# Eight cache copies in each MLP in place of twelve and four: when GpSimd starts the window copies of a two-layer decoder step

## The chip, the cores and the metric

The kernel runs on one core of a Trainium2 chip. The time is the device time of one execution in microseconds (us), and a time for a kernel is the median of several executions. Besides those there is one execution recorded by the hardware profiler, and every row below comes from it. The engines are TensorE (PE in the rows, its weight loads PEld), VectorE (DVE), ScalarE (ACT), GpSimd (POOL) and SyncE (SP). SP and POOL issue DMA transfers here, each on a queue of its own: SP's is q1, POOL's is q0.

## The reference, cut to what matters

One inference step of a two-layer decoder for a prompt of 512 tokens and 8 sample sequences of one token, all in float32. D_MODEL is 1024, the hidden width of the MLP is 4096.

```
layer 0: h += [dilated window attention | gated linear attention](rms_norm(h)) @ w_out
         h += sq_relu_mlp(rms_norm(h), w_up[0], w_down[0])
layer 1: h += ssd_mixer(rms_norm(h))
         h += sq_relu_mlp(rms_norm(h), w_up[1], w_down[1])
y = rms_norm(h)

def sq_relu_mlp(h, w_up, w_down):
    u = jnp.maximum(h @ w_up, 0)
    return (u * u) @ w_down

keep = min(A_BUF, k_all.shape[1])          # 2048
return mix @ w_out, k_all[:, -keep:], v_all[:, -keep:], gla_new
```

The last line is what the change is about. Of each of the 8 sample sequences the key window and the value window (2048 rows of 512 floats, 4 MB each) are returned moved up by one row: rows 1 to 2047 of the cache, and the new token's row at the end. The 16 windows are 64 MB that no engine computes with.

## The kernel before

The 520 columns (512 prompt tokens, 8 samples) stay in SBUF, feature-major. Weights stream in as **units** of 128 partitions x 1024 floats (512 KB) through a ring of 8 slots: SP loads unit w into slot w modulo 8 as soon as TensorE has finished unit w - 8. TensorE counts finished units in the semaphore `units_multiplied`, for which SP waits before each load and GpSimd before each cache copy.

Each MLP takes 64 units (`U_UP0` and `U_UP1` are the counts at which the two begin). It multiplies 2x2 blocks with seven products in place of eight, so a step of the MLP is a **quad**: seven products over the blocks of one pair of units (up projection, `quad` with one `w`) or of two pairs (down projection). A quad adds 2 or 4 to `units_multiplied` at its end, all at once. The MLP runs in two chunks: 8 up quads (units 0 to 16), 4 down quads (16 to 32), again 8 up quads (32 to 48) and 4 down quads (48 to 64). The place where the first chunk's last down quad is followed by the second chunk's first up quad, at 32 units done, is called the **turn** below.

Three of the seven products take sums of weight blocks, which VectorE makes from a pair of units with `sum_weights` (four additions, from line 1823 on), for the pair w + 2 in the middle of up quad w:

```
outs(n, w + 1, hid[:, f, 2], hid[:, f, 1], hid[:, f, 5], lambda: sum_weights(base, w + 2), nothing,
     nothing)
```

VectorE works strictly in order. In `outs` it first reads one PSUM bank (line 1863), then does `sum_weights`, then reads two more banks (lines 1866 and 1869), and TensorE may not start the third product of the next quad (ORDER is 1, 6, 5, 7, 2, 3, 4) before line 1866 has read its bank. In front of its first addition `sum_weights` waits for the loads of both units of its pair. The pair that the turn's first up quad sums is loaded only after the last down quad has released its slots, about 8 us before VectorE asks for it; in other up quads the load has two quads' time.

The cache copies are 64 transfers from HBM to HBM of 1 MB each (a window in 4 pieces, PIECES = 4; the last piece one row less), issued by GpSimd's queue one after the other with `cache_copy(units_done)`: it waits for that count of units and issues the next piece. The keys' 8 windows come first, then the values'. Nobody reads their results; GpSimd waits for all 64 at the very end of the program. Between the two groups of copies GpSimd's queue holds the transfers of layer 1's mixer.

Of the kernel before, what the change touches and what calls it, by code (L numbers as in the profile page):

```python
# [25 lines left out]
NB = 8  # L26
# [49 lines left out]
U_UP0 = U_OUT0 + DC  # L76
# [3 lines left out]
U_UP1 = U_OUT1 + DC * (CI // D)  # L80
# [31 lines left out]
PIECES = 4  # L112
# [37 lines left out]
def build(nc, A):  # L150
    ctx = ExitStack()
    with ctx:
        sems = {}

        def sem(name):
            if name not in sems:
                sems[name] = ctx.enter_context(nc.semaphore(name))
            return sems[name]
# [4 lines left out]
        def flat(ap):  # L163

            names = "abcd"[:len(ap.shape) - 1]
            return ap.rearrange(f"p {' '.join(names)} -> p ({' '.join(names)})")
# [205 lines left out]
        def _(sp):  # L372
# [40 lines left out]
            for high, (cols, _) in enumerate(MATMULS):  # L413
                for first, end, scaled in ((0, 2, "y_scaled_vector"), (Y_SHARE, DC, "y_scaled_pool"),
                                           (2, Y_SHARE, "y_scaled_vector")):
                    own = Y_SHARE if scaled == "y_scaled_vector" else DC - Y_SHARE
                    sp.wait_ge(sem(scaled), high * own + (end if scaled == "y_scaled_vector" else own))
                    sp.dma_start(A["y"][:, first:end, cols], hn[:, first:end, cols]).then_inc(sem("y_written"), 16)
                    parts += 1
# [3 lines left out]
        def _(pool):  # L423
            copy_sent = [0]

            def cache_copy(units_done):


                kind, b = COPIES[copy_sent[0] // PIECES]
                low = copy_sent[0] % PIECES * (WIN // PIECES)  # L430
                high = min(low + WIN // PIECES, WIN - 1)
                copy_sent[0] += 1
                if units_done:
                    pool.wait_ge(units_multiplied, units_done)
                src = A["cache_" + kind][b, low + 1:high + 1].rearrange("t d -> (t d)")
                dst = A["win_" + kind][b, low:high].rearrange("t d -> (t d)")
                pool.dma_start(dst, src).then_inc(caches_written, 16)
# [30 lines left out]
            for gp in range(GP):  # L468
# [9 lines left out]
                pool.dma_start(A["gla1"][gp], gs0[:]).then_inc(sem("gla_state_out"), 16)  # L478
                pool.wait_ge(sem("gla_chained"), gp + 1)
                pool.dma_start(A["pgla"][gp], gst[:, NCH]).then_inc(sem("gla_prompt_out"), 16)  # L480
            for n in range((2 * NB - 4) * PIECES):
                cache_copy(U_UP0 + 5 * n // PIECES)

            pool.wait_ge(units_multiplied, U_SSD)

# [38 lines left out]
            pool.wait_ge(sem("conv_kept"), 2 * CG)  # L524
            pool.dma_start(A["pconv"], flat(pconv[:])).then_inc(sem("layer1_out"), 16)
            pool.dma_start(A["sconv"], flat(sconv[:])).then_inc(sem("layer1_out"), 16)
            for n in range(4 * PIECES):
                cache_copy(U_UP1 + 3 * n)

            pool.wait_ge(hn_ready, HN_BEFORE[4] + DC)  # L530
            for high, (cols, _) in enumerate(MATMULS):
# [10 lines left out]
        def _(pe):  # L542
# [37 lines left out]
            def norm(r, banks=B[4:6]):  # L580

                pe.wait_ge(squares_added, (r + 1) * DC)
                for bank, (cols, _) in zip(banks, MATMULS):
                    mm(bank[:, 0:cols.stop - cols.start], ones, rstd[:, cols], start=True, stop=True).then_inc(
                        norm_summed, 1)
# [518 lines left out]
            for bank, (cols, _) in zip(B[6:8], MATMULS):  # L1104
                for k in range(DC):
                    rows = slice(k % 4 * CH_ALL, k % 4 * CH_ALL + CH_ALL)
                    x = mm(bank[rows, 0:LO], wdt[:, k, :], hn[:, k, cols], start=k < 4, stop=k >= DC - 4,
                           skip_group_check=True)
# [1292 lines left out]
```

## Time and profile before

| | us |
|---|---|
| median of 3 runs | 1778.42 (1776.77 to 1781.15) |
| profiled execution, first to last instruction (its span; the page gives no other time for it) | 1773.2 |
| PE busy | 1699.4 (96%) |
| DVE busy | 1029.2 (58%) |
| ACT busy | 389.5 (22%) |
| POOL busy | 128.7 (7%) |
| first MLP, units 0 to 64 | about 365 to 763 |
| second MLP | about 1354 to 1748 |

The span lies 5.2 us under the median of the unprofiled runs, and the two are not the same clock: a change in the span is carried over to the median as a difference. In the table busy time is the union of an engine's instructions; issuing a DMA is not counted. A row of the views names the line of the source, the engine, the tile written and the tiles read, how many there were, and, in square brackets, how long the engine had been idle before and which instruction or transfer ended that wait.

### The profile page before, as it was taken

To read this page: it belongs to the slowest core of one execution; us is meant where nothing else is said; L and a number is where in the kernel's file an instruction comes from. 1 tells how busy PE (TensorE), PEld (TensorE's weight loads), DVE (VectorE), ACT (ScalarE), POOL (GpSimd) and SP (SyncE) were. 2 spreads that over 40 slices of the span, in tenths; PEclk is the share of its full clock that TensorE was granted. 3 is DMA by queue.
4 is the path that set the end of the run, shared out by engine and by line. 5 is a ranking of instruction groups with operands and counts; after the bars stand their busy time and mean duration, and the time that the engine had idled before them with its cause. 6 is when DMAs were issued, how large, how long until landed. Compare 5 with 4: busy or idle time off the path is not lost.

```text
span 1773.2 us, 22727 instructions
## 1 busy us (share of the span) xinstructions
PE 1699.4 (96%) x8350; PEld 1441.8 (81%) x8350; DVE 1029.2 (58%) x1916; ACT 389.5 (22%) x956; POOL 128.7 (7%) x205
## 2 busy tenths in 40 slices
PE   8999988999999999999999999999999999999994
PEld 6777667778888888877888888888888888888883
DVE  6556855465534554466788776677433554444454
ACT  2322021123100220013324432344001320023100
POOL 1001300000000000001101110111000000000001
PEclk9999989999999999999999999799999999999997
DMA  8213621165466655523333343244032432353211
GB/s 305 66 60 104 195 88 38 39 212 191 189 236 233 255 202 190 214 68 125 146 134 108 134 145 134 66 152 179 38 131 95 155 131 107 131 190 148 90 48 48
DMA packets 50640, 244.63 MB, mean 138 GB/s; under 512 B 7832, under 2 KB 11096, under 8 KB 45424
## 3 DMA queue, kind: packets, MB, share of 16 engines
q1 hardware_dynamic: 37776, 124.07, 20.5%
q0 software_dynamic: 12624, 119.21, 17.5%
q8 instruction: 58, 0.95, 0.2%
q14 instruction: 38, 0.31, 0.1%
q10 hardware_dynamic: 144, 0.09, 0.0%
HBM read 227.89 MB, written 82.53 MB: 175 GB/s over the span
## 4 chain that ended last, share of the span: by engine, by line
PE 87%; DVE 8%; issue 2%; DMA 1%; ACT 1%; DVEq 0%; SPq 0%; ACTq 0%
PE bank L971 43%; PE bank L567 31%; PE bank L1145 3%; PE bank L1042 1%; PE bank L1060 1%; PE bank L1065 1%; DMA ring<-units 1%; PE bank L1074 1%; DVE yrstd L2084 1%; PE bank L678 1%; DVE conv L2046 1%; DVE gt L1551 0%; DVE ss L2128 0%; PE bank L633 0%; PE bank L690 0%
## 5 line engine op out<-in xcount | busy, mean ns | idle before, releaser
L567 PE MATMUL bank<-hn,ring 128*128 128x260 f32 x2240 | 539.0, 394 | 8.4 <-ACT xs L1398 4.5
L567 PEld LDWEIGHTS bank<-hn,ring 128*128 128x128 f32 x2240 | 420.9, 194 | 74.7 <-issue 11.8
L971 PE MATMUL bank<-hid,ring 128*128 128x260 f32 x1024 | 231.0, 382 | 0.0
L971 PEld LDWEIGHTS bank<-hid,ring 128*128 128x128 f32 x1024 | 194.6, 190 | 29.9
L971 PE MATMUL bank<-hid,ssum 128*128 128x260 f32 x768 | 174.2, 382 | 0.0
L971 PEld LDWEIGHTS bank<-hid,ssum 128*128 128x128 f32 x768 | 145.9, 190 | 22.4
L971 PE MATMUL bank<-hn,ring 128*128 128x260 f32 x512 | 123.3, 383 | 1.8 <-DVE hnt L1837 1.8
L971 PE MATMUL bank<-hnt,ring 128*128 128x260 f32 x512 | 123.0, 382 | 0.0
L971 PE MATMUL bank<-hnt,ssum 128*128 128x260 f32 x512 | 118.0, 383 | 1.6 <-DVE hid L1866 1.6
L1857 DVE TENSOR_TENSOR u<-bank,p1c 128x260 f32<-128x260 f32 x48 | 20.6, 428 | 161.2 <-PE bank L971 159.1
L971 PEld LDWEIGHTS bank<-hn,ring 128*128 128x128 f32 x512 | 97.2, 190 | 17.1 <-DVE hnt L1837 2.3
L971 PEld LDWEIGHTS bank<-hnt,ssum 128*128 128x128 f32 x512 | 97.2, 190 | 16.9 <-DVE hid L1866 2.0
L971 PEld LDWEIGHTS bank<-hnt,ring 128*128 128x128 f32 x512 | 97.3, 190 | 14.9
L1346 ACT ACTIVATE hid<-hid 128x260 f32<-128x260 f32 x96 | 40.3, 419 | 252.7 <-DVE hid L1863 174.1
L1862 DVE TENSOR_TENSOR u<-bank,u 128x260 f32<-128x260 f32 x48 | 20.6, 428 | 122.9 <-PE bank L971 122.8
L2046 DVE SCALAR_TENSOR_TENSOR conv<-xe,pg,conv 128x512 f32<-128x512 f32 x96 | 72.1, 751 | 3.4
L1358 ACT ACTIVATE p1c<-bank 128x260 f32<-128x260 f32 x48 | 18.4, 383 | 241.3 <-PE bank L971 241.3
L567 PE MATMUL bank<-mixT,ring 128*128 128x260 f32 x224 | 56.4, 411 | 6.2 <-DVE h L1809 6.2
L971 PE MATMUL bank<-hn,ssum 128*128 128x260 f32 x256 | 61.5, 383 | 0.2
L1823 DVE TENSOR_TENSOR ssum<-ring 128x512 f32<-128x512 f32 x64 | 44.2, 691 | 28.9 <-DMA ring<-units 26.9
L1042 PEld LDWEIGHTS bank<-conv,ss 128*128 128x128 f32 x256 | 52.5, 213 | 9.2
L567 PEld LDWEIGHTS bank<-mixT,ring 128*128 128x128 f32 x224 | 45.0, 204 | 17.0 <-DVE h L1809 8.0
(369 smaller groups left out, 2074.7 us busy)
## 6 DMA issues: line engine op xcount, KB each, us to landing
ring<-units SPq DMA_DIRECT2D x224, 512.0 KB, 4.3
seg<-cums POOLq DMA_DIRECT2D x8, 1024.0 KB, 4.8
ss<-ssm POOLq DMA_DIRECT2D x8, 1024.0 KB, 7.8
xb<-sxs POOLq DMA_DIRECT2D x8, 1024.0 KB, 5.1
out_ssm<-ss POOLq DMA_DIRECT2D x8, 1024.0 KB, 5.9
out_win_k<-cache_k POOLq DMA_DIRECT2D x8, 1022.0 KB, 9.0
out_win_v<-cache_v POOLq DMA_DIRECT2D x8, 1022.0 KB, 6.7
gath<-cache_k POOLq DMA_DIRECT2D x12, 256.0 KB, 6.3
```

What stands on the lines that cost most here:

```text
L567: x = mm(half(n), ring[:, s, k], src[:, first + k, cols], start=start and k == blocks[0], stop=last and k == blocks[-1])
L678: x = mm(B[MIXED][AD * e:AD * e + AD, kt * P:TP], vtok[:, kt, AD * e:AD * e + AD], pt[:, e, PT_AT[kt]:PT_AT[kt] + TP - kt * P], start=kt = ...
L971: x = mm(bank[:, 0:LO], weight(m, w, q % (DC // 2)), operand(m, q), start=q == 0 and m not in (2, 3), stop=q == every - 1, skip_group_chec ...
L1042: x = mm(B[6][:, n:n + 1], flat(ss0[:, b, 2 * i:2 * i + 2, :]), conv[:, d, 3, TP + b:TP + b + 1], start=True, stop=True, skip_group_check= ...
L1060: x = mm(B[6 + j // 2][CHD * (j % 2):CHD * (j % 2) + CHD, t * P:(t + 1) * P], xdt[:, t, j, :], seg[:, j, t, :], start=True, stop=True, ski ...
L1145: x = mm(bank(n), ring[:, w, k], yout[:, part * DC + k, cols], start=part == 0 and k == 0, stop=part == 1 and k == DC - 3, skip_group_chec ...
L1346: ins = run(out, src, ACT.Relu)
L1358: run(p1c[:], B[4][:, 0:LO], ACT.Copy).then_inc(sem("p1_copied"), 1)
L1823: first = tick(V.tensor_tensor(ssum[:, s, 0], a21, a22, ALU.add), "vec_step")
L1857: do(V.tensor_tensor(u2[:], B[5][:, 0:LO], p1c[:], ALU.add), "banks_read")
L1862: do(V.tensor_tensor(u3[:], B[7][:, 0:LO], u2[:], ALU.add), "banks_read")
L2046: cdo(V.scalar_tensor_tensor(out, xe[:, j, tap:tap + TP], pg[:, d, 4 * j + tap:4 * j + tap + 1], out, ALU.mult, ALU.add), "taps_done" if t ...
```

## The change

Of the 64 pieces, 32 are started in each MLP in place of 48 in the first and 16 in the second. The counts for which piece n waits change with it: 0, 1, 3, 5, 7, 8, 10, 12, ... (7n/4, rounded down, n from 0 to 31) in both MLPs, in place of 0, 1, 2, 3, 5, 6, ... (5n/4, up to 58) in the first and 0, 3, 6, ... 45 in the second.

```
-            for n in range((2 * NB - 4) * PIECES):
-                cache_copy(U_UP0 + 5 * n // PIECES)
+            for n in range(NB * PIECES):
+                cache_copy(U_UP0 + 7 * n // PIECES)
...
-            for n in range(4 * PIECES):
-                cache_copy(U_UP1 + 3 * n)
+            for n in range(NB * PIECES):
+                cache_copy(U_UP1 + 7 * n // PIECES)
```

Only GpSimd's queue holds other rows after the change. At the end of the first MLP, where the keys' last window is followed by four windows of values (`out_win_v<-cache_v`) and then by the first transfers of layer 1's mixer (`cums`, `seg`), this becomes:

```order
 L437 DMA out_win_k<-cache_k 16x16384 x3
 L437 DMA out_win_k<-cache_k 16x16352
-L437 DMA out_win_v<-cache_v 16x16384 x3
-L437 DMA out_win_v<-cache_v 16x16352
...
 L493 DMA cums<-yout 32x512
 L495 DMA seg<-cums 128x2048
```

The pair of rows with a minus stands there four times: sixteen pieces leave this place, and the keys' last piece is now the last before the mixer. On the same queue, in the second MLP in front of the final scaling of `hn` on GpSimd (line 534), they come back:

```order
 L437 DMA out_win_v<-cache_v 16x16384 x3
 L437 DMA out_win_v<-cache_v 16x16352
+L437 DMA out_win_v<-cache_v 16x16384 x3
+L437 DMA out_win_v<-cache_v 16x16352
...
 L534 TENSOR_TENSOR hn<-hn,rstd 128x260 x6
```

The pair with a plus stands there four times too. The sequence of the 64 pieces is unchanged; the counts they wait for don't show in these rows.

Since a quad raises the count by 2 or 4 at once, pieces leave in groups. Around the turn the groups are, by the two formulas:

| count reached | first MLP before | second MLP before | both after |
|---|---|---|---|
| 20 (from 16) | 17, 18, 20: three | 18: one | 17, 19: two |
| 24 | 21, 22, 24: three | 21, 24: two | 21, 22, 24: three |
| 28 | 25, 26, 27, 28: four | 27: one | 26, 28: two |
| 32 (the turn) | 30, 31, 32: three | 30: one | 29, 31: two |
| 34 | 33: one | 33: one | 33: one |
| 52 (from 48) | 50, 51, 52: three | none | 49, 50, 52: three |
| 56 | 53, 55, 56: three | none | 54: one |
| 60 | 57, 58: two | none | none |

## Rows read from the trace of the kernel before

**Rows 1.** The page: span, engines' busy time, granted TensorE clock by 40 slices (tenths).
```profile
span 1773.2 us, 22727 instructions
...
PE 1699.4 (96%) x8350; PEld 1441.8 (81%) x8350; DVE 1029.2 (58%) x1916; ACT 389.5 (22%) x956; POOL 128.7 (7%) x205
...
PEclk9999989999999999999999999799999999999997
```

**Rows 2.** Groups by line, PE, 358 to 763 us (busy, mean ns, idle before, releaser).
```profile
L971 PE MATMUL bank<-hn,ring 128*128 128x260 f32 x256 | 61.8, 383 | 1.8 <-DVE hnt L1837 1.8
...
L971 PE MATMUL bank<-hnt,ssum 128*128 128x260 f32 x256 | 59.2, 383 | 1.6 <-DVE hid L1866 1.6
```

**Rows 3.** Groups by line, PE, 1346 to 1749 us.
```profile
L971 PE MATMUL bank<-hnt,ssum 128*128 128x260 f32 x256 | 58.9, 382 | 0.0
```

**Rows 4.** The chain that ended last, in order of time (start, us, what).
```profile
565.70 13.47 DMA ring<-units
```

**Rows 5.** Timeline, POOL, first MLP (start, us, pieces issued, idle before).
```profile
540.68 1.92 POOL L437 DMA_DIRECT2D out_win_k<-cache_k  x4 [23.11 <-PE bank L971]
565.22 1.44 POOL L437 DMA_DIRECT2D out_win_k<-cache_k  x3 [22.63 <-PE bank L971]
577.50 0.49 POOL L437 DMA_DIRECT2D out_win_k<-cache_k  x1 [10.83 <-PE bank L971]
```

**Rows 6.** Timeline, POOL, second MLP.
```profile
1502.35 0.96 POOL L437 DMA_DIRECT2D out_win_v<-cache_v  x2 [24.06 <-PE bank L971]
1526.90 0.49 POOL L437 DMA_DIRECT2D out_win_v<-cache_v  x1 [23.58 <-PE bank L971]
1551.45 0.49 POOL L437 DMA_DIRECT2D out_win_v<-cache_v  x1 [24.06 <-PE bank L971]
...
1754.69 2.66 POOL L534 TENSOR_TENSOR hn<-hn,rstd 128x260 f32<-128x260 f32 x3 [116.83 <-DVE rstd L1530]
```

**Rows 7.** Timeline, DVE and PE, the first MLP's turn and the quad before it.
```profile
557.59 0.69 DVE L1823 TENSOR_TENSOR ssum<-ring 128x512 f32<-128x512 f32 x1 [1.25 <-DMA ring<-units]
...
572.51 0.43 DVE L1863 TENSOR_TENSOR hid<-bank,u 128x260 f32<-128x260 f32 x1
...
578.79 1.92 PE L971 MATMUL bank<-hnt,ssum 128*128 128x260 f32 x8
579.29 0.69 DVE L1823 TENSOR_TENSOR ssum<-ring 128x512 f32<-128x512 f32 x1 [6.35 <-DMA ring<-units]
...
582.30 2.02 PE L971 MATMUL bank<-hnt,ssum 128*128 128x260 f32 x8 [1.59 <-DVE hid L1866]
```

**Rows 8.** Timeline, DVE, the second MLP's turn and a later down quad.
```profile
1559.20 0.69 DVE L1823 TENSOR_TENSOR ssum<-ring 128x512 f32<-128x512 f32 x1
...
1689.87 0.69 DVE L1823 TENSOR_TENSOR ssum<-ring 128x512 f32<-128x512 f32 x1
```

**Rows 9.** Line 374, second load behind one, two, three and four copies: issue, landing.
```profile
L374 SPq DMA_DIRECT2D ring<-units x1: 333/333/333, 1527.4 to 1527.4; - x1
DMA to landing us min/median/max: 7.1/7.1/7.1
...
L374 SPq DMA_DIRECT2D ring<-units x1: 332/332/332, 1502.8 to 1502.8; - x1
DMA to landing us min/median/max: 10.7/10.7/10.7
...
L374 SPq DMA_DIRECT2D ring<-units x1: 333/333/333, 565.7 to 565.7; - x1
DMA to landing us min/median/max: 13.5/13.5/13.5
...
L374 SPq DMA_DIRECT2D ring<-units x1: 333/333/333, 516.6 to 516.6; - x1
DMA to landing us min/median/max: 14.0/14.0/14.0
...
L374 SPq DMA_DIRECT2D ring<-units x1: 333/333/333, 541.1 to 541.1; - x1
DMA to landing us min/median/max: 16.3/16.3/16.3
```

## The prediction, made before the changed kernel ran

> **What bounds the kernel.** I read the page's busy times first: TensorE is busy for 1699.4 of 1773.2 us, VectorE for 1029.2, and the granted clock stands at 9 tenths or more in all but three slices of 40 [rows 1]. The copies use no engine, so they can cost time only where a wait ends on a transfer. So I went to the two MLPs, the only stages in which copies run, and looked at what TensorE waited for there. In the first MLP there are two idle times worth naming, 1.8 us at its start, on VectorE's preparation of the inputs, and 1.6 us on line 1866 [rows 2]. In the second MLP the same product has 0.0 [rows 3]. So everything that a gentler first MLP can give back is at most 3.4 us, 0.2% of the time; and the 1.8 us has no transfer in it.
>
> The 1.6 us is the place of interest. The chain of waits shows a weight load on it, issued at 565.70, for 13.47 us [rows 4], and the timeline tells how it gets there [rows 7]. VectorE was done with line 1863 at 572.51 + 0.43 = 572.94. It then sat idle for 6.35 us until the load had landed, made the four weight sums from 579.29 on, and read the bank of line 1866 after that. TensorE had ended its product at 578.79 + 1.92 = 580.71 and began the next at 582.30: 1.59 us idle. This is the turn from the first chunk to the second. GpSimd had issued three copies at 565.22, beside the load [rows 5].
>
> **What the change does, step by step.**
>
> Step 1, how late a load is behind copies. At the end of a down quad SP issues four loads, and GpSimd its copies at the same time. The first load is ahead of the copies. The second waits longer the more copies there are: 7.1 us from issue to landing with one, 10.7 with two, 13.5 and 14.0 with three, 16.3 with four [rows 9]; the numbers of copies are those of the timeline [rows 5, 6] (the three at 516 are the table's). That is about 3.1 us for each copy.
>
> Step 2, when TensorE notices. In the first MLP's turn the sums could have begun 1.59 us earlier without changing anything less than TensorE's wait: at 579.29 - 1.59 = 577.70, which is 577.70 - 565.7 = 12.0 us after the second load's issue. So one copy (7.1) and two (10.7) pass, and three (13.5) don't. VectorE itself asks at 572.94, 7.2 us after the issue, so with two copies it still waits for about 3.5 us, in TensorE's cover. If that cover, 4.8 us of slack, were gone, those 3.5 us would be lost twice.
>
> Step 3, the first MLP. The turn gets two copies in place of three, so the second load lands at about 565.7 + 10.7 = 576.4 and TensorE has 1.3 us to spare. The term is -1.59 us. The group before it, four copies at 540.68, becomes two; there VectorE waited for 1.25 us at 557.59 and TensorE for nothing [rows 2, 7], so this is worth 0. The same holds for thinner groups in the up quads, where a load has two quads' time.
>
> Step 4, the second MLP. Its turn gets two copies in place of one. Before, VectorE began its sums at 1559.20 without a wait [rows 8]. The turn lies 1551.45 - 565.22 = 986.23 us after the first one [rows 5, 6], so TensorE's deadline is 577.70 + 986.23 = 1563.93, and the load would land at about 1551.9 + 10.7 = 1562.6. VectorE waits for some 3.4 us, TensorE for 0. The down quads' groups of three (counts 24 and 52) are harmless by the same measure: a load landing 13.5 to 14.0 us after an issue at 1675.4 is there by 1688.9 to 1689.4, and VectorE asks at 1689.87 [rows 8]; even 1.25 us later cost TensorE nothing at 557.59. The term is 0.
>
> Step 5, the queue and the end. On GpSimd's queue the copies of the second MLP stand in front of the final scaling. The last piece now waits for count 54, which a down quad reaches as 56, some 49 us before the end of the MLP (two quads of 24.6, the distance of neighbouring groups [rows 5, 6]). A copy then lands within about 10 us, and GpSimd sits idle for 116.83 us before the scaling at 1754.69 [rows 6]. So there are about 40 us of cover, and the term is 0. In the first MLP the queue is free earlier for the mixer of layer 1, whose first transfers wait for that mixer's own work.
>
> Sum: -1.59 + 0 + 0 = -1.6 us against the span, 1771.6. Bounds for the term that the trace doesn't show, a turn of a program with two copies in both MLPs: from below 0 (a landing up to 12.0), from above 1.5 to 2.0 us each, if two copies there behaved as the three did (13.5 and 14.0). I take 0, since 10.7 was read with the same down-quad pattern, in the same kernel. Carried over to the median, 1778.42 - 1.6 = **1776.8 us**.
>
> A page bears on step 1. The Trainium skill, "DMA: Bandwidth & Descriptors", section on the anatomy of one DMA, gives a transfer as 2.0 us plus its bytes at 436 GB/s. If that is stretched over all that is in flight at the turn (two loads of 0.5 MB and three copies of 1 MB), my estimate from it is 11.6 us, under the limit of 12.0: there would be no stall before, and the change would be worth 0, which is the second case below. The row says 13.5 us and an idle TensorE, so the trace disagrees and I go by it.
>
> **The rivals.**
>
> *No gain.* The second load at the two turns lands later than it did in the one group of two that I read, since loads and copies begin at moments that differ by tenths of a us; at 12.8 us (two thirds of the way from 10.7 to 14.0) each turn loses 0.8, and 1.6 is lost for the 1.6 gained: 1778.4. Or the executions without a profile don't have the stall at all, which gives the same time. For it speaks that 1.3 us of spare time is little; against it that one more copy costs 3.1 us, so a turn would have to lie almost half a copy off.
>
> *Slower.* The copies' place in the second MLP: its turn, which had no wait, becomes a stall, and the first MLP's stays. If the second load were as late as behind four copies, 16.3, each turn would stall for 4.3 us: 1778.4 - 1.6 + 8.6 = 1785.4. It decides from stalls of 3.45 us each (together 6.9, less the 1.6 is 5.3), a landing at 15.4, and no row with three copies is that late. So it is unlikely.
>
> *Faster by much.* The first MLP's copies slow something that no wait shows. TensorE's idle time there is 3.4 us in all, so 1775.0 is the floor by this trace, and more would need a cause outside of it, such as the executions without a profile stalling oftener than this one: 1772 for four such stalls in place of one.
>
> **How the numbers follow.** About 0.3%, 5.3 us, is what a measurement of this kernel can tell from no change (its three runs lie 4.4 apart). I give 0.62 to my forecast, 0.27 to no gain, 0.05 to slower and 0.06 to faster by much. The first two lie within 0.3%, which makes 0.89 for the same. For the range I take the forecast less half of the runs' spread, 1776.8 - 2.3 = 1774.5, and no gain with the slowest of the runs shown, 1778.4 + 2.8 = 1781.2; what lies outside are the two outer cases and little else.
>
> **What would show it.** In the changed kernel's trace the groups at the turns should hold two copies each; the second load there should land 10 to 11.5 us after its issue; VectorE should wait for 3 to 4 us on line 1823 at both turns; TensorE's idle time on line 1866 should be 0.0 in both MLPs; the first MLP should be 1.6 us shorter from its first copy to the last product, and the second as long as before. GpSimd should idle for some 50 us before the final scaling. The prediction is wrong if TensorE stalls at either turn, or if the span moves by more than 5 us with the waits as I expect them, since then the copies act on something that I haven't found.

## The result, and the profile after

The changed kernel took 1771.16 us (median of 7 executions, 1761.86 to 1773.29), the kernel before 1780.19 beside it (7 executions, 1775.42 to 1785.46): a ratio of 0.9941, 95% interval [0.9914, 0.9969]. That is faster by 9 us, clear of 1 by its interval, where 1.6 were forecast, and it lies below the stated range. The profiled executions lie only 3.0 us apart, 1773.2 [rows 1] and 1770.2:

```profile
span 1770.2 us, 22727 instructions
...
PEclk9999989999999999999999979999999999999997
```

At the place of the forecast the changed kernel does what the prediction said. In the groups by line of its first MLP, the product that had 1.6 us of idle time [rows 2] has none:

```profile
L971 PE MATMUL bank<-hnt,ssum 128*128 128x260 f32 x256 | 58.9, 382 | 0.0
```

GpSimd's timeline of the changed kernel has two pieces at each turn (at 566.48 and 1548.49 us), and the final scaling still waits for VectorE and not for a copy:

```profile
1751.73 2.66 POOL L534 TENSOR_TENSOR hn<-hn,rstd 128x260 f32<-128x260 f32 x3 [55.47 <-DVE rstd L1530]
```

On VectorE's timeline the sums at the two turns wait for their load, in TensorE's cover:

```profile
577.53 0.69 DVE L1823 TENSOR_TENSOR ssum<-ring 128x512 f32<-128x512 f32 x1 [3.33 <-DMA ring<-units]
...
1558.97 0.69 DVE L1823 TENSOR_TENSOR ssum<-ring 128x512 f32<-128x512 f32 x1 [2.77 <-DMA ring<-units]
```

And the second load lands after 10.5 and 9.9 us, by the view of line 374 at the two turns (10.7 was taken):

```profile
L374 SPq DMA_DIRECT2D ring<-units x1: 1372/1372/1372, 567.0 to 567.0; - x1
DMA to landing us min/median/max: 10.5/10.5/10.5
...
L374 SPq DMA_DIRECT2D ring<-units x1: 333/333/333, 1549.0 to 1549.0; - x1
DMA to landing us min/median/max: 9.9/9.9/9.9
```

So the MLPs give 1.6 us, and the rest has to be somewhere else. The first hint is in the list of the changed kernel's seven executions, which gives the mean granted clock of TensorE for each, 1 being full speed: spans of 1760.0 and 1760.1 us stand at 0.984 and 0.985, 1766.4 at 0.982, and 1769.4 to 1771.5 at 0.978 to 0.980. A slower execution is one in which TensorE had its lower clock for longer.

Where, the stretches of layer 1's mixer show. Its groups of heads run in a loop of three passes on TensorE, ScalarE and VectorE, two groups a pass (`with dve.Fori(0, (CG - 2) // 2) as i`); between the passes the engine returns to the loop's start, twice in all. (The expectations below call a pass a turn of the loop; it has nothing to do with the turn of an MLP.) The changed kernel's timeline, VectorE at the first return to the loop's start and TensorE after both returns:

```profile
989.87 0.21 DVE L2107 COPY tabg<-tab 128x100 f32 x1 [3.92 <-issue]
...
1011.86 0.68 PE L567 MATMUL bank<-hn,ring 128*128 128x260 f32 x2 [1.80 <-DVE ss L2128]
...
1136.46 0.68 PE L567 MATMUL bank<-hn,ring 128*128 128x260 f32 x2 [1.90 <-DVE ss L2128]
```

VectorE issues nothing for 3.9 us at the return, and by 22 us later TensorE has stood 1.8 us for VectorE's states; in the groups without a return there is neither. The kernel before has the same two waits of TensorE:

```profile
1013.29 0.68 PE L567 MATMUL bank<-hn,ring 128*128 128x260 f32 x2 [1.87 <-DVE ss L2128]
...
1129.80 0.68 PE L567 MATMUL bank<-hn,ring 128*128 128x260 f32 x2 [2.04 <-DVE ss L2128]
```

What follows them differs. Stretches of the kernel before (the column after POOL's is the granted clock):

```profile
1012.00:1037.00 25.00, 23.71 (x131) 20.66 (x132) 19.49 (x38) 3.98 (x11) 1.29 (x3) 0.86 0.25 84
1129.00:1154.00 25.00, 24.20 (x103) 20.61 (x104) 14.52 (x24) 3.73 (x10) 0.60 (x1) 0.59 0.18 54
```

and of the changed kernel:

```profile
1012.00:1037.00 25.00, 25.00 (x100) 21.08 (x101) 14.01 (x24) 3.94 (x11) 0.60 (x1) 0.52 0.22 76
1129.00:1154.00 25.00, 22.99 (x143) 19.80 (x142) 21.61 (x38) 8.58 (x25) 0.60 (x1) 1.00 0.29 102
```

In shorter stretches the column stands at 1.00 or at 0.50 (0.50 from 1014 to 1034 us in the changed kernel). With these two levels a mean of 0.52 over 25 us is 24 us at the lower one (1.2 GHz in place of 2.4), 0.59 is 20.5 and 0.86 is 7. So after such a wait the clock fell for about 20 to 24 us, or for less, or not at all. It costs half of that: from the first wait's end to the second's it is 1136.46 - 1011.86 = 124.6 us in the changed kernel (24 us at the lower level) and 1129.80 - 1013.29 = 116.5 in the kernel before (7 us), 8.1 us more for 17 us more at the lower level.

### The profile page after: what moved, and what is told of

Same layout as the page of the kernel before. It is cut to its first block, busy times and chain, and to the rows that moved or that the text cites. A ratio compares the mean times of both kernels' runs of the same rounds, so it can differ in the third digit from the quotient of the medians.

```text
span 1770.2 us, 22727 instructions
## 1 busy us (share of the span) xinstructions
PE 1696.9 (96%) x8350; PEld 1439.8 (81%) x8350; DVE 1030.4 (58%) x1916; ACT 389.1 (22%) x956; POOL 129.0 (7%) x205
## 3 DMA queue, kind: packets, MB, share of 16 engines
q1 hardware_dynamic: 37776, 124.07, 20.5%
## 4 chain that ended last, share of the span: by engine, by line
PE 88%; DVE 8%; issue 2%; ACT 1%; DMA 0%; DVEq 0%; SPq 0%; ACTq 0%
PE bank L971 44%; PE bank L567 31%; PE bank L1145 3%; PE bank L1042 1%; PE bank L1060 1%; PE bank L1065 1%; PE bank L1074 1%; DVE yrstd L2084 1%; PE bank L678 1%; DVE conv L2046 1%; DVE gt L1551 0%; DVE ss L2128 0%; PE bank L633 0%; PE bank L690 0%; DMA h<-xT 0%
```

## The experiments

Two theories stood against each other. By the **clock theory** the 1.6 us of the turn are the change's own, and the other 7 are lower-clock stretches after the two returns, which come or don't come according to the moment at which TensorE's wait falls. By the **turn theory** or the **volume theory** the gain is made in the MLPs: by a stall at the turn that is longer in other executions, or by the sixteen pieces less in the first MLP.

**The two kernels again, and one part of the change at a time.** `before_thin_turn` is the kernel before with its 48 and 16 pieces, in which the three pieces of the first turn wait for one quad more; `after_turn3` is the changed kernel with a third piece back at that turn:

```
before_thin_turn:  cache_copy(U_UP0 + (33 if 24 <= n < 27 else 5 * n // PIECES))
after_turn3:       cache_copy(U_UP0 + (29 if n == 16 else 7 * n // PIECES))
```

before_again: 

> The kernel before, unchanged, against itself, to see how far two sets of executions of one program lie apart and how span and mean granted clock go together in them. Turn theory (the gain comes from the stall at the first MLP's turn, 1.6 us in the profile, longer in other executions): ratio 1.000 within 0.2%, spans 1773 to 1784. Clock theory (most of the 9 us is a granted clock that happened to be lower in the executions of before, in stages that the change doesn't touch): the executions spread by 8 us or more, the span follows the mean clock, and the ratio may leave 1 by up to 0.3%.

after_again: 

> The changed kernel once more. Turn theory: about 0.994 again. Clock theory: the ratio moves towards 0.998 to 0.999, since only the 1.6 us of the turn are the change's own.

before_thin_turn: 

> Before, with 48 and 16 pieces as they were, but the three pieces that start at the first MLP's turn wait for one quad more. Turn theory: TensorE's 1.6 us on line 1866 is gone and the ratio is that of the whole change, about 0.994. Volume theory (fewer copies in the first MLP are what counts, wherever they start): the stall is gone, and the ratio stays at 0.999 to 1.000. Clock theory: 0.998 to 1.000.

after_turn3: 

> The changed kernel with 32 and 32 pieces, but three of them start at the first MLP's turn, as before, in place of two. Turn theory: the stall of 1.6 us is back and the ratio is 1.000. Volume theory: the stall is back, and the ratio is 0.995 to 0.996. Clock theory: 0.998 to 1.001.

| | median, range (us) | ratio to before |
|---|---|---|
| before (13 executions) | 1780.70, 1768.24 to 1783.63 | |
| before_again (8) | 1773.65, 1771.32 to 1782.63 | 0.9979 [0.9955, 1.0003] |
| after_again (6) | 1769.51, 1760.43 to 1772.87 | 0.9918 [0.9896, 0.9940] |
| before_thin_turn (5) | 1771.31, 1770.60 to 1773.32 | 0.9945 [0.9932, 0.9958] |
| after_turn3 (6) | 1773.63, 1765.33 to 1777.02 | 0.9943 [0.9923, 0.9962] |

The gain is there again, so it isn't chance, against what the clock theory expected of after_again. The number of pieces isn't the cause: before_thin_turn keeps 48 and 16 and has about all of the gain. But after_turn3 has its stall back (1.8 us on line 1866 in its profile) and kept most of the gain, against the turn theory; its 0.9943 lies outside of what any of the three theories expected of it. And the executions of one program lie 12 to 15 us apart: most of those of the changed kernel near 1761 and 1771, most of those of before near 1771 and 1781.

**Taking the returns away, and adding the delay alone.** The `unrolled` kernels write out VectorE's loop; the `plus4` kernels add four matmuls that nobody reads in the first MLP, 1.75 us of TensorE work with no transfer in it:

```
unrolled:  -            with dve.Fori(0, (CG - 2) // 2) as i:
           +            for i in range((CG - 2) // 2):
plus4:     +            for _ in range(4 if layer == 0 and c == 1 and f == 2 else 0):
           +                mm(B[3][:, 0:LO], ones, hn[:, 0, 0:LO], start=True, stop=True)
```

after_unrolled: 

> The changed kernel with VectorE's loop over the layer-1 groups written out, so that VectorE has no gap of 3.9 us at each return to the loop's start, and TensorE doesn't wait 1.8 to 2.1 us for VectorE's states (line 2128) some 24 us later. Clock theory (after that wait the granted clock falls to its lower level for about 20 us in some executions, at about 1023 or 1141 us, and costs 10 to 11 us each time): no such stretch in the profile, ratio to before 0.985 to 0.989 (1756 to 1762 us), and executions within 5 us of each other apart from the attention stage. Turn theory: only the 3.8 us of the two waits go, ratio 0.990 to 0.992, spread as before.

before_unrolled: 

> The kernel before with the same loop written out. Clock theory: the stretches are gone here too, and what is left between this and after_unrolled is the stall at the first MLP's turn, 1.2 to 1.8 us, 0.1%. Turn or volume theory: the two stay 0.4 to 0.7% apart.

after_plus4: 

> The changed kernel with four matmuls more in the first MLP's second chunk (0.44 us each, 1.75 us in all, into a bank that nobody reads): TensorE is as late for layer 1 as with the stall, but without any waiting on a transfer. Clock theory: the times look like those of before or of the run with three copies at the turn, 1774 to 1783, with lower-clock stretches after both loop returns in the profile: more than 1.75 us are lost. Turn and volume theories: 1.75 us more than the changed kernel, 1771 to 1773, ratio 0.994 to 0.996.

before_plus4: 

> The kernel before with the same four matmuls more, so about 3.4 us later for layer 1 than the changed kernel. Clock theory: if one shift of 1.6 to 1.8 us takes the stretches from one picture to the other, twice that may take them back: 1772 to 1776, less than before although 1.75 us of work are added, ratio 0.995 to 0.998. Turn and volume theories: 1.75 us more than before, ratio 1.001.

| | median, range (us) | ratio to before |
|---|---|---|
| before (23) | 1779.51, 1761.80 to 1783.89 | |
| after_unrolled (6) | 1754.85, 1753.54 to 1756.08 | 0.9871 [0.9849, 0.9893] |
| before_unrolled (6) | 1757.34, 1756.21 to 1759.60 | 0.9889 [0.9867, 0.9911] |
| after_plus4 (12) | 1775.99, 1766.04 to 1783.32 | 0.9990 [0.9964, 1.0017] |
| before_plus4 (12) | 1774.55, 1766.43 to 1780.97 | 0.9984 [0.9958, 1.0010] |

This decides between the theories. Without the returns the executions of each kernel lie within 3.4 us, their ranges don't overlap, and the medians of the two are 2.5 us apart, 0.14%, in place of 9. In after_unrolled the copy of line 2107 has no gap, TensorE doesn't wait on line 2128, and in the view of the same stretches the clock is full:

```profile
1012.00:1037.00 25.00, 25.00 (x157) 22.08 (x156) 18.95 (x36) 3.21 (x9) 2.21 (x4) 1.00 0.47 179
...
1129.00:1154.00 25.00, 23.89 (x149) 20.69 (x148) 17.04 (x36) 6.71 (x16) 2.60 (x5) 1.00 0.53 194
```

And 1.75 us of work, added to the changed kernel in a place where no transfer is waited for, cost it about all of its gain. Its profile (span 1780.8) has the lower clock after both returns:

```profile
1012.00:1037.00 25.00, 23.20 (x100) 19.44 (x98) 14.94 (x24) 3.58 (x10) 0.60 (x1) 0.59 0.19 63
1129.00:1154.00 25.00, 23.04 (x87) 19.52 (x85) 17.30 (x27) 6.99 (x20) 0.00 (x0) 0.70 0.13 42
```

In before_plus4 the same work did not make the kernel slower as a simple sum would, but its interval holds 1.000, and 1.001 at its very end: this one tells nothing for sure.

**What the lower clock follows, and the price of a turn by itself.** `after_filled` keeps VectorE's loop and gap, and gives TensorE four matmuls to do in front of its wait, in the first group of each pass of the loop. `unrolled_turn3` and `unrolled_turn4` are after_unrolled with three pieces at the first MLP's turn, and with four at both turns. `after_turn3_more` is after_turn3 unchanged, in twelve executions more:

```
after_filled:    +                for _ in range(4):
                 +                    mm(hi(n), ones, hn[:, 0, LO:T], start=True, stop=True)
unrolled_turn3:  cache_copy(U_UP0 + (29 if n == 16 else 7 * n // PIECES))
unrolled_turn4:  cache_copy(U_UP0 + (29 if 16 <= n < 20 else 7 * n // PIECES))    # U_UP1 likewise
```

after_filled: 

> The changed kernel with VectorE's loop and its gap left as they are, and four matmuls more (1.75 us, into a bank that the next product overwrites) in front of TensorE's wait for VectorE's states, in the first group of each turn of the loop: TensorE is busy where it idled, and no earlier done. Clock theory: it is TensorE's idle time there that the lower clock follows, so no lower-clock stretch after the loop returns; about the unrolled kernel's time plus what the two waits and the three fillings cost, 1757 to 1763, ratio 0.988 to 0.991, executions within 5 us. If the loop's return itself (code loading) lowers the clock: as the changed kernel or up to 5 us slower, with executions 10 us apart.

unrolled_turn3: 

> The changed kernel with VectorE's loop written out, and three pieces at the first MLP's turn in place of two. Turn's price alone: TensorE's stall of 1.2 to 1.8 us is back, and the time is that of the kernel before with the same loop written out, 1756.5 to 1758, 0.1% over after_unrolled. Volume theory: 1754.9 plus no more than half of that.

unrolled_turn4: 

> The changed kernel with VectorE's loop written out, and four pieces at the turns of both MLPs. By the working of the prediction (a second load lands 16.3 us after its issue behind four copies, TensorE can stand 12.0): two stalls of 4.3 us, 8.6 in all, 1763 to 1764. If VectorE's lateness costs TensorE nothing in executions without a profile: 1755.

after_turn3_more: 

> The changed kernel with three pieces at the first MLP's turn, once more, since six executions were few. Clock theory: stretches at one or both loop returns, executions from 1765 to 1783 and a ratio between 0.995 and 1.000. Volume theory: 0.994 to 0.996 with no execution over 1778.

| | median, range (us) | ratio to before |
|---|---|---|
| before (23) | 1780.83, 1769.26 to 1786.72 | |
| after_filled (6) | 1761.55, 1758.38 to 1763.42 | 0.9904 [0.9874, 0.9934] |
| unrolled_turn3 (6) | 1756.79, 1754.73 to 1758.66 | 0.9878 [0.9849, 0.9908] |
| unrolled_turn4 (12) | 1769.64, 1766.48 to 1772.71 | 0.9947 [0.9929, 0.9966] |
| after_turn3_more (12) | 1772.83, 1770.32 to 1783.50 | 0.9985 [0.9961, 1.0009] |

after_filled does more work than the changed kernel and is no slower: 1761.55 us for 1769.5 and 1771.2, a ratio of 0.9904 for 0.9918 and 0.9941 (intervals that overlap, beside other sets of before). On VectorE's timeline the gap of the first return is still there:

```profile
991.47 0.21 DVE L2116 COPY tabg<-tab 128x100 f32 x1 [3.92 <-issue]
```

TensorE's wait for VectorE's states isn't, and in the two stretches after the returns the clock stays up:

```profile
1012.00:1037.00 25.00, 24.74 (x157) 21.48 (x156) 21.15 (x40) 4.65 (x13) 2.21 (x4) 1.00 0.30 99
...
1129.00:1154.00 25.00, 24.74 (x154) 21.69 (x154) 21.19 (x39) 4.64 (x13) 2.21 (x4) 1.00 0.38 139
```

So it is TensorE's idle time that the lower clock follows, not the return to the loop's start.

unrolled_turn3 is 1.9 us over after_unrolled, with 1.8 us of idle time on line 1866 in its profile: the turn's price, in a program that doesn't hide it in the clock's spread. The granted clock of its profile is 1.00 on both sides of that wait, so here a wait of 1.8 us cost no more than itself. unrolled_turn4 lost 14.8 us where 8.6 were worked out. (Both differences are to an after_unrolled that was measured in another set of runs; the medians of before in the two sets are 1.3 us apart.) In its list of waits TensorE stands on line 1866 for (us in total, times, longest):

```profile
PE bank L971 <- DVE hid L1866: 10.1, 2, 5.5
```

And these are the stretches around the ends of the two waits (586.26 and 1560.46 us):

```profile
583.00:592.00 9.00, 5.74 (x14) 4.55 (x15) 5.34 (x10) 1.84 (x5) 0.00 (x0) 0.62 0.36 146
...
1560.00:1566.00 6.00, 5.54 (x18) 4.51 (x19) 2.82 (x7) 1.84 (x5) 0.00 (x0) 0.72 0.23 93
```

The waits are 10.1 us (8.6 worked out). The rest is the clock again, here inside an MLP: 0.62 over 9 us and 0.72 over 6 are 6.8 and 3.4 us at the lower level. Of the first, 1.4 us (0.79 over the 3.26 us before 586.26) still lie in the wait and cost nothing. The other 8.8 cost half, 4.4; 10.1 + 4.4 = 14.5 for a measured 14.8.

after_turn3_more has seven executions from 1770 to 1773 and four over 1781, and a profile (span 1781.7) with a clock of 0.60 and 0.72 in the two stretches. With the first six, that is 4 executions of 18 over 1778 us; of the changed kernel it is none of 13, and of the kernel before 45 of 74, all sets together. So times like those of two stretches came only with the stall, or with the four matmuls in its place (5 of 12 in after_plus4, 2 of 12 in before_plus4), but how often was not the same from kernel to kernel.

The profiles of the kernels that keep the loop sort in the same way. The three without stall or added matmuls (the changed kernel, after_again, before_thin_turn) have the lower clock after the first return alone, 0.52 to 0.53 in the stretch from 1012 us and 1.00 in that from 1129 us. The six with either (before, before_again, after_turn3, after_turn3_more, after_plus4, before_plus4) all have it after the second, 0.59 to 0.72, and four of them for some time after the first, 0.59 to 0.86. Being late in the first MLP by 1.2 us (the stall of before_again) or more thus went with another place of the lower clock in layer 1, whatever made TensorE late.

## Why the prediction was wrong

**What held.** Steps 1 and 2 held: the second load behind two copies came after 10.5 and 9.9 us, under the 12.0 that TensorE can stand, and VectorE's waits of 3.3 and 2.8 us lay in TensorE's cover. Step 3 held, -1.59 us: the product's idle time is 0.0, and unrolled_turn3 against after_unrolled gives 1.9 us for a stall of 1.8. Step 4 held: 0 in the second MLP. Step 5 held: 55 us of idle time on GpSimd before the final scaling. The fit of the Trainium skill, "DMA: Bandwidth & Descriptors", section on the anatomy of one DMA, by which there would be no stall before, had been set aside rightly: behind three copies again, in after_turn3, TensorE stood 1.8 us. (The section gives the fit for transfers from GpSimd; the load that was late is one of SP's.)

**What failed** is the sentence behind the sum, "carried over to the median, 1778.42 - 1.6", together with the floor of the rival *faster by much* (1775.0, "TensorE's idle time there"). Both take it that 1.6 us less in the first MLP leave layer 1 as it is, only earlier. The row of the granted clock had been read [rows 1], and its three low slices were passed over as few. One of them is the stretch at 1129 to 1154 us, worth 10 us, and it stands in a stage that the change moves and doesn't touch. What the runs showed in place of that sentence: with the returns written out the change is worth 2.5 us, and the rest of the 9 us are low-clock stretches of layer 1 that came less often. The time of this kernel is some 1760 us and 10 to 11 more for each such stretch: the changed kernel's spans of 1760 go with the highest mean clocks, its profile of 1770 has one stretch, and the profiles of after_plus4 and after_turn3_more, 1780.8 and 1781.7, have two, beside the 1.8 us or so that their matmuls or stall add. Most executions of before lie at the time of two; both of its profiles had less.

The prediction had named its own sign for this: waits as expected and a span moved by more than 5 us. The two profiled spans are 3.0 us apart, but the medians 9. The rival *faster by much* forecast 1772, close to the 1771.16 measured, but from stalls at the turn that come oftener; no profile of the two kernels has more than one, and that the time came close is luck.

The text ahead of the prediction also took the 5.2 us between span and median for two clocks that differ. The changed kernel's list has 1.8 us around each span (1772.03 for 1770.2). With these the profile of before, 1773.2, is an execution of 1775.0, faster than all of the seven, and the other 3.4 us were a difference between executions. They don't enter the sum, but they were the sign that the profiled execution had less of something than the others.

**What is shown, and what isn't.** Shown: TensorE's wait after each return of VectorE's loop is what the lower clock follows (after_filled, the unrolled kernels); without it the change is worth 2.5 us; and 1.75 us of other work in the first MLP undoes about all of the gain (after_plus4). Only argued: that the stall at the turn acts through the moment alone at which these waits fall. The waits are alike in all traces that have them, 1.7 to 2.1 us, and the rows don't tell why the clock fell after one and not after another. A set of executions of the kernel before against itself came to 0.9979, so part of any ratio here is that of how often the stretches came.

## What to carry to other kernels

When a program's executions lie in lumps, look first at the mean granted clock of each and then for the stretch in which it falls: a change that saves 2 us elsewhere can appear as 10, or as nothing, and only the pair of kernels without that stretch shows its own worth. A wait of TensorE of some 2 us can cost 10 more, as after the returns here, or nothing more, as at the first MLP's turn; keeping it busy after the returns, even with work that nobody reads, took the stretches away, and writing VectorE's loop out, with the copies as changed, gave the fastest version, 1754.85 us, 0.9871 of before. Copies that nobody waits for are best spread by the count of transfers that they meet: here each copy of 1 MB started beside a load made that load some 3 us later.

## What the runs showed of the hardware

VectorE issued nothing for 3.9 us at each return to the start of a loop whose body is two groups long, and had no such gap with the body written out. The Trainium skill, "Runtime: NRT & Kernel Launch", section on instruction fetch mechanics, says that a taken branch out of the fetched code forces a fetch before execution goes on, and prefers full unrolling; the trace agrees in that the gap, 3.9 us a return, is gone with the loop; that a fetch fills it, no run here shows.

TensorE's clock fell to its lower level after some of its waits of 1.7 to 2.1 us in layer 1's mixer, where it is otherwise busy, and stayed there for up to 24 us although it had work without a pause (25.00 of 25 us busy in the changed kernel). After waits of 1.2 to 1.9 us at the first MLP's turn the granted clock stayed at 1.00. The Trainium skill, "TensorE: Matmul & The Clock Gate", section "Loop structure matters more than you think", says that back-to-back matmuls keep the clock up and a long wait between them loses it; the direction agrees, and the waits that were enough here are short (1.80 us in the changed kernel).
